# Combining the last expert pair's rows by a slot-by-token matrix product instead of a scatter through DRAM

## The chip, the cores and the metric

One NeuronCore of a Trainium2 chip runs the whole program. The metric is the device time of one execution in microseconds; a kernel's time is the median of its runs. The program works on five engines (TensorE, VectorE, ScalarE, GpSimd and SyncE, which only issues DMAs here) that meet through semaphores; each engine has its own instruction stream.

## What is computed

The reference is one transformer layer on 512 tokens of width 1024. The first half (a gated recurrence, a differential attention and a memory attention, then an output projection added to `x`) is not touched but for one wait. The second half is a mixture of 32 experts, of which every token uses two:

```python
combine = (one_hot(g_idx)[:, :, None] * (g_gate[:, None] * e_w)[:, None, :])
out = jnp.zeros_like(xt)
for g in range(N_GROUPS):
    h = jax.nn.silu(jnp.einsum('td,edf->tef', xt, wg[g])) * jnp.einsum('td,edf->tef', xt, wu[g])
    out = out + jnp.einsum('tef,efd->td', h * combine[:, g, :, None], wd[g])
x = x + out
```

## The kernel before, in words

The expert stage works on 16 pairs of experts, each expert with 64 slots, so that a pair fills the 128 partitions. One pass over the 16 pairs is a round; more rounds follow only where an expert has more than 64 tokens. How many are needed is counted on the chip (`count_rounds`, into `nr_i`). Round 0 is written out as straight code. Behind it, `all_rounds` puts a loop on every engine: the engine loads the count from `nr_i` (L452), and seven times (`Fori`, L453) tests whether the round is wanted (`If`, L454) and branches past the body where it is not. The body is the round written out once more. With these inputs one round is enough, so that every engine walks seven times past a body that it does not execute.

In a round, for each pair: VectorE builds a one-hot table (`one_hot`), TensorE turns it into slot indices (`slot_table`), VectorE writes them (`indices`), GpSimd gathers the pair's token rows from DRAM by an indirect DMA (`gather`), TensorE transposes them (`x_turn`) and multiplies them with the gate and up weights (`gate_up`, L1119), ScalarE and VectorE form the gated activation (`swish` L883, `gated_h` L1515), and TensorE multiplies by the down weights (`down`, L1144) into the two PSUM banks `po`. The result, 128 slots by 1024, is copied to `y_sb` in two halves, one by ScalarE (L897), one by VectorE (L1523). GpSimd then writes the 128 rows to the DRAM buffer `y_scratch` by an indirect DMA (`scatter`, L674). That buffer has two rows for each token, one for its first expert and one for its second, and over the 16 pairs every row is written once.

SyncE loads the weights ahead into six buffers (1 MB a DMA, L499 and L502), and is through with them some 45 us before the end. When all 16 scatters have landed, GpSimd sets `all_scattered` (L687 to L689), SyncE reads `y_scratch` back in eight DMAs of 512 KB (L562) into the tile `res`, which lies on two weight buffers that pair 15 does not use, VectorE adds the eight pieces to `x_sb` (L1553), and after every second add SyncE stores 128 rows of the result (L566). SyncE waits for these stores (`out_stored`), and all engines meet at the end of the block (L195).

At the start of the program GpSimd sets up constants (L590 to L604), and SyncE loads the weight chunks of the first half in order, the fourth of them when the first has been used up (L508). The first gate activation of ScalarE is at L763; it is the first to write the tile `ra`.

Of the kernel before, what the change touches and what calls it, by code (L numbers as in the profile page):

```python
# [5 lines left out]
P = 128  # L6
# [47 lines left out]
def build(nc, a, out):  # L54
# [140 lines left out]
    with ExitStack() as ctx:  # L195
# [76 lines left out]
        def table(*shape):  # L272
# [17 lines left out]
        rti = sb("rti", [P, 2, TB, 8], U32)  # L290
        carrier = sb("carrier", [1, 4])
        idx = sb("idx", [P, LISTS, 2], U32)
        gw = sb("gw", [P, LISTS, 1])
        nr_i = sb("nr_i", [P, 1], I32)
        cnt = sb("cnt", [P, 16])

        act = act_t.rearrange("p (k n) -> p k n", k=KT)

# [50 lines left out]
            sem(n) for n in ("wr_ready", "r_exp_in", "r_exp_out", "sel_ready", "cum_read", "nr_ready"))  # L350
        xg_clear, gu_done = sem("xg_clear"), sem("gu_done")
        xg_loaded = [sem(f"xg_loaded{g}") for g in range(2)]
        res_in = [[sem(f"res_in{b}_{c}") for c in range(2)] for b in tb]
        res_added, out_stored, all_scattered = sem("res_added"), sem("out_stored"), sem("all_scattered")
        carried = [sem("gather_carried"), sem("scatter_carried")]
# [92 lines left out]
        def all_rounds(eng, round_):  # L448
# [4 lines left out]
            with eng.Fori(1, ROUNDS) as r:  # L453
                with eng.If(r < rounds):  # L454
                    round_(r)

        def arrived(r, p, buffers, per_pair):
# [8 lines left out]
        def _(sync):  # L466
# [74 lines left out]
            def weights(r):  # L541
                if isinstance(r, int):
                    first_weights()
                else:
                    sync.wait_ge(y_done, r * PAIRS)
# [12 lines left out]
            sync.wait_ge(all_scattered, 1)  # L558
            y_v = y_dram.rearrange("(c t p) d -> c t p d", c=2, p=P)
            for b in tb:  # L560
                for c in range(2):
                    sync.dma_start(res[:, b, c, :], y_v[c, b]).then_inc(res_in[b][c], 16)  # L562
            o_v = out[0].rearrange("(t p) d -> t p d", p=P)
            for b in tb:
                sync.wait_ge(res_added, b + 1)
                sync.dma_start(o_v[b], x_sb[:, b, :]).then_inc(out_stored, 16)  # L566
            sync.wait_ge(out_stored, 16 * TB)

        @block.gpsimd  # L570
        def _(pool):
# [17 lines left out]
            def more_constants():  # L589
# [99 lines left out]
            pool.tensor_tensor(carrier[0:1, 2:3], half_neg[0:1, 0:1], half_neg[0:1, 0:1], ALU.mult).then_inc(all_scattered, 1)  # L689

        @block.scalar
        def _(act_e):
# [198 lines left out]
            def y_half(r, p):  # L892
                n = r * PAIRS + p
                act_e.wait_ge(y_done, n + 1)
                if not isinstance(n, int) or n >= 1:
# [12 lines left out]
        def _(pe):  # L908
# [202 lines left out]
            def gate_up(r, p):  # L1111

                n, u = r * PAIRS + p, p % 2
                pe.wait_ge(xt_ready, n + 1)
                pe.wait_ge(gate_up_in[p % RING], arrived(r, p, RING, 64))
                for k in range(KT):
                    for s in range(2):
# [15 lines left out]
            def down(r, p):  # L1133
# [12 lines left out]
                last.then_inc(y_done, 1)  # L1146

            def round_(r):
                for p in range(3):
                    slot_table(r, p)  # L1150
                x_turn(r, 0)
                for p in range(PAIRS):
# [4 lines left out]
                    if p + 3 < PAIRS:  # L1157
                        slot_table(r, p + 3)
                    down(r, p)
            all_rounds(pe, round_)  # L1160

        @block.vector
        def _(dve):
# [325 lines left out]
            def indices(r, p):  # L1490
# [3 lines left out]
                for s in range(2):  # L1494
                    half = slice(s * CAP, (s + 1) * CAP)
                    dve.tensor_scalar(idx[half, j, :], tab_bank[half, 3 * s:3 * s + 2], BIG, None, ALU.add)
                    ins = dve.tensor_copy(gw[half, j, :], tab_bank[half, 3 * s + 2:3 * s + 3])
                ins.then_inc(idx_ready, 1)
# [19 lines left out]
            def y_half(r, p):  # L1518
                n = r * PAIRS + p
                dve.wait_ge(y_done, n + 1)  # L1520
                if not isinstance(n, int) or n >= 1:
                    dve.wait_ge(scattered, n * 16)
                dve.tensor_copy(y_sb[:, 512:1024], po[1][:, :]).then_inc(y_copied1, 1)  # L1523

            def round_(r):
                if not isinstance(r, int):
                    dve.wait_ge(scattered, r * (16 * PAIRS))
                    dve.tensor_scalar(posm[:, :, :], posm[:, :, :], -float(CAP), None, ALU.add).then_inc(round_done, 1)
# [7 lines left out]
                if isinstance(r, int):  # L1536
                    count_rounds()
                for p in range(PAIRS):
                    if p + 3 < PAIRS:
                        one_hot(r, p + 3)  # L1540
                    gated_h(r, p)
# [4 lines left out]
                    y_half(r, p)  # L1546
            all_rounds(dve, round_)

            for b in tb:  # L1550
                for c in range(2):
                    dve.wait_ge(res_in[b][c], 16)
                    ins = dve.tensor_tensor(x_sb[:, b, :], x_sb[:, b, :], res[:, b, c, :], ALU.add)  # L1553
                    if c == 0:
                        link(ins)
                ins.then_inc(res_added, 1)

# [18 lines left out]
```

## Time and profile before

| | |
|---|---|
| median of three runs | 670.7 us (670.34 to 671.08) |
| the profiled execution's own time | 670.03 us |
| its span in the trace | 668.3 us |
| TensorE busy | 84% of the span |
| VectorE, ScalarE, GpSimd busy | 43%, 25%, 16% |
| HBM read and written | 142.15 MB and 12.58 MB |

### The profile page before, as it was taken

What the parts mean: (1) busy time and instruction counts of PE and PEld (TensorE: products, weight loads), DVE (VectorE), ACT (ScalarE), POOL (GpSimd) and SP (SyncE); (2) the same over time, 40 slices, a digit from 0 to 9 for tenths busy, and PEclk for the clock granted to TensorE, in tenths of its full rate; (3) what the DMA queues carried; (4) which work ended last, traced back from release to release, by engine and by line L of the source; (5) the groups of instructions that cost most, each with busy time, mean ns of one, the idle gap of its engine ahead of it and who ended that gap; (6) DMA issues with size and microseconds to landing.
All of it is one profiled execution on the core that took longest, in us unless ns stands there. A gap on an engine that the chain in (4) does not pass through costs nothing.

```text
span 668.3 us, 7103 instructions
## 1 busy us (share of the span) xinstructions
PE 561.4 (84%) x2497; PEld 336.8 (50%) x2497; DVE 287.0 (43%) x674; ACT 165.1 (25%) x327; POOL 104.8 (16%) x152
## 2 busy tenths in 40 slices
PE   3499999879999999899798669999998887888720
PEld 2378778667787754354464364445443333333200
DVE  4568644873536354566764552223222222211105
ACT  5244466633535222222311000101100000000000
POOL 2610032332112000100101110221221111110000
PEclk9599999889999999999989757999998898889875
DMA  8803340330302461000006982999999999999518
GB/s 315 284 3 127 95 157 0 127 126 1 126 1 84 168 243 72 2 31 1 32 1 270 414 340 103 419 420 418 419 419 420 420 417 422 419 419 419 238 61 338
DMA packets 33894, 146.87 MB, mean 220 GB/s; under 512 B 6235, under 2 KB 6398, under 8 KB 21566
## 3 DMA queue, kind: packets, MB, share of 16 engines
q1 hardware_dynamic: 28542, 135.60, 51.0%
q0 software_dynamic: 4736, 8.66, 3.6%
q10 hardware_dynamic: 576, 2.10, 0.8%
q8 instruction: 22, 0.36, 0.2%
q14 instruction: 18, 0.15, 0.1%
HBM read 142.15 MB, written 12.58 MB: 232 GB/s over the span
## 4 chain that ended last, share of the span: by engine, by line
PE 29%; SPq 16%; DMA 7%; DVE 5%; issue 4%; ACT 1%; POOL 0%; POOLq 0%; DVEq 0%; ACTq 0%
SPq L499 11%; PE pa L969 10%; PE pa L1119 8%; SPq L502 5%; DMA ring<-in_w_expert_up 4%; PE po L1144 3%; PE pt L919 2%; DMA ring<-y_scratch 2%; PE ps L1039 2%; PE ps L1014 2%; PE pt L1108 1%; PE ps L1098 1%; PE po L1025 1%; DMA work<-xn_scratch,idx 1%; DVE upper L1324 1%
## 5 line engine op out<-in xcount | busy, mean ns | idle before, releaser
L1119 PE MATMUL pa<-upper,work 128*64 128x512 f32 x176 | 86.9, 651 | 18.0 <-DMA act_t<-in_w_expert_up 8.4
L1119 PE MATMUL pa<-ring,work 128*64 128x512 f32 x256 | 85.6, 635 | 4.2 <-DMA ring<-in_w_expert_up 4.2
L969 PE MATMUL pa<-ring,upper 128*128 128x512 f32 x192 | 87.8, 601 | 0.0
L1515 DVE SCALAR_TENSOR_TENSOR memq<-memq,gw,pa 128x256 f32<-128x256 f32 x16 | 7.7, 480 | 130.2 <-ACT memq L883 130.2
L969 PE MATMUL pa<-ring_r 128*128 128x512 f32 x160 | 63.4, 396 | 0.0
L1119 PEld LDWEIGHTS pa<-upper,work 128*64 128x64 f32 x176 | 25.8, 151 | 74.6 <-issue 72.8
L969 PE MATMUL pa<-x_sb_r,ring_r 128*128 128x512 f32 x128 | 53.9, 421 | 4.1 <-DVE ring_r L1415 4.1
L969 PEld LDWEIGHTS pa<-ring,upper 128*128 128x128 f32 x192 | 35.1, 192 | 39.4 <-issue 39.4
L969 PE MATMUL pa<-x_sb_r,act_t_r 128*128 128x512 f32 x128 | 51.0, 398 | 0.0
L969 PE MATMUL pa<-ring_r,memq_r 128*128 128x512 f32 x128 | 42.6, 410 | 8.4 <-DVE act_t_r L1409 8.4
L654 POOL TENSOR_TENSOR carrier<-half_neg 1x1 f32<-1x1 f32 x32 | 10.9, 342 | 213.8 <-ACT gates_w L897 193.0
L883 ACT ACTIVATE memq<-pa 128x256 f32<-128x256 f32 x16 | 6.1, 383 | 148.8 <-PE pa L1119 148.8
L1119 PEld LDWEIGHTS pa<-ring,work 128*64 128x64 f32 x256 | 27.1, 146 | 28.0 <-issue 28.0
L1144 PE MATMUL po<-upper,memq 128*64 128x512 f32 x88 | 40.1, 598 | 0.9 <-ACT memq L890 0.9
L1144 PE MATMUL po<-ring,memq 128*64 128x512 f32 x128 | 40.2, 599 | 0.5 <-ACT memq L890 0.5
L1119 PE MATMUL pa<-act_t,work 128*64 128x512 f32 x80 | 38.3, 636 | 0.0
L919 PE MATMUL pt<-ident,upper 128*128 128x128 f32 x120 | 21.7, 311 | 19.3 <-DVE upper L1180 8.8
L969 PEld LDWEIGHTS pa<-ring_r 128*128 128x128 f32 x160 | 30.9, 193 | 6.9 <-issue 1.0
L1523 DVE COPY gates_w<-po 128x512 f32<-128x512 f32 x16 | 11.1, 692 | 51.9 <-PE po L1144 51.9
L969 PEld LDWEIGHTS pa<-ring_r,memq_r 128*128 128x128 f32 x128 | 25.4, 198 | 14.0 <-issue 8.6
L919 PEld LDWEIGHTS pt<-ident,upper 128*128 128x128 f32 x120 | 16.1, 167 | 28.4 <-issue 14.2
L969 PEld LDWEIGHTS pa<-x_sb_r,ring_r 128*128 128x128 f32 x128 | 24.8, 194 | 10.3 <-issue 5.6
(207 smaller groups left out, 941.8 us busy)
## 6 DMA issues: line engine op xcount, KB each, us to landing
ring<-in_w_expert_down SPq DMA_DIRECT2D x16, 1024.0 KB, 26.1
ring<-in_w_expert_gate SPq DMA_DIRECT2D x16, 1024.0 KB, 23.2
ring<-in_w_expert_up SPq DMA_DIRECT2D x16, 1024.0 KB, 26.2
ring<-in_w_in SPq DMA_DIRECT2D x6, 2048.0 KB, 8.7
upper<-in_w_expert_gate SPq DMA_DIRECT2D x11, 1024.0 KB, 23.9
upper<-in_w_expert_up SPq DMA_DIRECT2D x11, 1024.0 KB, 26.2
upper<-in_w_expert_down SPq DMA_DIRECT2D x11, 1024.0 KB, 26.1
ring<-in_w_out SPq DMA_DIRECT2D x3, 2048.0 KB, 8.7
```

What stands on the lines that cost most here:

```text
L499: sync.dma_start(slots[e % SLOTS][:, m * w:(m + 1) * w], v[e]).then_inc(gate_up_in[e // 2 % RING], 16)
L502: sync.dma_start(slots[e % SLOTS][:, 2 * w:3 * w], wd_v[e]).then_inc(down_in[e // 2 % RING], 16)
L654: pool.tensor_tensor(carrier[0:1, i:i + 1], half_neg[0:1, 0:1], half_neg[0:1, 0:1], ALU.mult).then_inc(carried[i], 1)
L919: last = pe.transpose(dst[0:src.shape[1], o:o + src.shape[0]], src, ident[0:src.shape[0], 0:src.shape[0]])
L969: last = pe.matmul(dst[:, :], x, y, start=(i == 0), stop=(i == len(pairs) - 1))
L1014: pe.matmul(dst[:, 0:(b + 1) * P], q_t[d, h, b * P:(b + 1) * P], k_t[d, h, 0:(b + 1) * P], start=True, stop=True).then_inc(ps_done, 1)
L1025: last = pe.matmul(po[(TB + b) % 2][:, h * HD:(h + 1) * HD], p_t[:, (nm + u) % 2, t * P:(t + 1) * P], v_sb[:, t, h * HD:(h + 1) * HD], sta ...
L1039: last = pe.matmul(dst[:, 0:NR], x2_t[b % 2][:, i, :], wr[:, i, :], start=(i == 0), stop=(i == KT - 1))
L1119: last = pe.matmul(pa[u][half, :].rearrange("p (w f) -> p w f", w=2), x_t[:, u, k, half], expert_gu(2 * p + s)[:, :, k, :], start=(k == 0) ...
L1144: last = pe.matmul(po[h][half, :], h_t[:, u, i, half], expert_d(2 * p + s)[:, i, h * 512:(h + 1) * 512], start=(i == 0), stop=(i == 1))
L1515: dve.scalar_tensor_tensor(h_sb, silu, gw[:, p % LISTS, :], pa[p % 2][:, FE:2 * FE], ALU.mult, ALU.mult).then_inc(h_ready, 1)
L1523: dve.tensor_copy(y_sb[:, 512:1024], po[1][:, :]).then_inc(y_copied1, 1)
```

## The change

The last pair's rows no longer go through DRAM. VectorE builds a matrix `place` of 128 slots by 512 tokens that is 1 where a slot belongs to a token (`places`: the token number of each slot, kept by `indices` in `slot_tok`, against a row of token numbers in `cmask`). ScalarE copies both halves of the pair's result to `y_sb`. TensorE multiplies `place` with `y_sb` in eight matrix products of 128x128 by 128x512 (`mix`), which alternate between two PSUM banks `pa`, and VectorE adds each product to `x_sb` (`add_mixed`).

The other 15 pairs are scattered as before. SyncE reads `y_scratch` back as soon as pair 14's scatter has landed, and VectorE adds these pieces (`add_scattered`) ahead of the products. Since the last pair's rows of `y_scratch` are no longer written, the whole buffer (4 MB) is filled with zeros at the start of the program, from a zeroed stretch of `ra`. The adds and the stores stand now inside round 0, ahead of the loop over the rounds, and GpSimd instead of SyncE waits for the stores. In the loop's body every pair is combined by the product, so that the bodies of VectorE and TensorE become longer; they are not executed with these inputs.

```diff
@@ SyncE, chunk loads of the first half
+                if c == RING:
+                    sync.wait_ge(zero_ready, 1)
+                    sync.dma_start(y_dram.rearrange("(n p) d -> p n d", p=P),
+                                   zeros.unsqueeze(1).to_broadcast([P, 2 * TB, D])).then_inc(y_zeroed, 16)
                 if c >= RING:
                     sync.wait_ge(pa_done, chunk_end(c - RING))
@@ SyncE, the end
-            all_rounds(sync, weights)
-            sync.wait_ge(all_scattered, 1)
...
+            def round_(r):
+                weights(r)
+                if isinstance(r, int):
+                    sync.wait_ge(scattered, 16 * (PAIRS - 1))
+                    for b in tb:
+                        for c in range(2):
+                            sync.dma_start(res[:, b, c, :], y_v[c, b]).then_inc(res_in[b][c], 16)
...
+                for b in tb:
+                    if isinstance(r, int):
+                        sync.wait_ge(mix_added, 2 * b + 2)
+                    sync.dma_start(o_v[b], x_sb[:, b, :]).then_inc(out_stored, 16)
+            all_rounds(sync, round_)
@@ GpSimd
                 pool.tensor_copy(tok[:, :], tok_i[:, :]).then_inc(more_consts, 1)
+                pool.memset(zeros, 0.0).then_inc(zero_ready, 1)
...
-                    scatter(r, p)
+                    if not on_chip(r, p):
+                        scatter(r, p)
...
-            pool.wait_ge(scattered, rounds * (16 * PAIRS))
+            pool.wait_ge(out_stored, rounds * (16 * TB))
@@ ScalarE
+                if (g, f) == ('ga', 0):
+                    act_e.wait_ge(y_zeroed, 16)
...
                 act_e.activation(y_sb[:, 0:512], po[0][:, :], ACT.Copy).then_inc(y_copied0, 1)
+                if isinstance(r, int) and on_chip(r, p):
+                    act_e.activation(y_sb[:, 512:1024], po[1][:, :], ACT.Copy).then_inc(y_copied1, 1)
@@ TensorE, behind down of the last pair
+            def mix(r, p):
+                n, m = r * PAIRS + p, mixes(r, p)
+                pe.wait_ge(y_copied0, n + 1)
+                pe.wait_ge(y_copied1, n + 1)
+                pe.wait_ge(place_ready, m + 1)
+                for b in tb:
+                    for h in range(2):
+                        i = 2 * b + h
+                        if i >= 2:
+                            pe.wait_ge(mix_added, m * (2 * TB) + i - 1)
+                        pe.matmul(pa[h][:, :], place[:, b * P:(b + 1) * P], y_sb[:, h * 512:(h + 1) * 512],
+                                  start=True, stop=True).then_inc(mixed, 1)
@@ VectorE
+            def add_mixed(r, p):
+                m = mixes(r, p)
+                if isinstance(r, int):
+                    dve.wait_ge(res_added, TB)
...
+                for b in tb:
+                    for h in range(2):
+                        o = slice(h * 512, (h + 1) * 512)
+                        dve.wait_ge(mixed, m * (2 * TB) + 2 * b + h + 1)
+                        dve.tensor_tensor(x_sb[:, b, o], pa[h][:, :], x_sb[:, b, o], ALU.add).then_inc(mix_added, 1)
...
+                    link(dve.tensor_copy(cmask[:, 0:CAP], iota_s[:, :]))
+                    link(dve.tensor_scalar(cmask[:, CAP:2 * CAP], iota_s[:, :], float(CAP), None, ALU.add))
```

The end of VectorE's stream, before: the last pair's `gated_h` and its half of the copy, then the loop over the rounds, and behind the loop the eight adds. The lines left out are the body of the loop.

```order
L1515 SCALAR_TENSOR_TENSOR memq<-memq,gw,pa 128x256 [waits ht_done,silu_ready]
L1523 COPY gates_w<-po 128x512 [waits scattered,y_done]
L452 TENSOR_LOAD nr_i [waits nr_ready]
L452 ISA x2
L453 UNCONDITIONAL_BRANCH
L454 COMPARE_AND_BRANCH
...
L453 COMPARE_AND_BRANCH
L1553 TENSOR_TENSOR x_sb<-x_sb,ring 128x1024 [waits res_in0_0]
L1553 TENSOR_TENSOR x_sb<-x_sb,ring 128x1024 [waits res_in0_1,dve_step]
```

And after the change, from the same `gated_h` on (L1565 there); of the eight adds of `add_scattered` the first and the last stand here.

```order
L1565 SCALAR_TENSOR_TENSOR memq<-memq,gw,pa 128x256 [waits ht_done,silu_ready]
L1593 TENSOR_TENSOR x_sb<-x_sb,ring 128x1024 [waits res_in0_0]
...
L1593 TENSOR_TENSOR x_sb<-x_sb,ring 128x1024 [waits res_in3_1,dve_step]
L1609 TENSOR_TENSOR x_sb<-pa,x_sb 128x512 [waits mixed,res_added]
L1609 TENSOR_TENSOR x_sb<-pa,x_sb 128x512 [waits mixed] x7
L456 TENSOR_LOAD nr_i [waits nr_ready]
L456 ISA x2
L457 UNCONDITIONAL_BRANCH
L458 COMPARE_AND_BRANCH
```

The eight adds have moved from behind the loop to ahead of it, the eight adds of the products stand between, and nothing is left behind the loop. The body that the branch passes over had 196 rows of this listing before and has 516 after.

The end of SyncE's stream, before: the last weight loads, the loop, then the read-back and the stores.

```order
L502 DMA ring<-in_w_expert_down 128x2048
L452 TENSOR_LOAD nr_i [waits nr_ready]
L452 ISA x2
L453 UNCONDITIONAL_BRANCH
...
L453 COMPARE_AND_BRANCH
L562 DMA ring<-y_scratch 128x1024 [waits all_scattered]
L562 DMA ring<-y_scratch 128x1024 x7
L566 DMA out<-x_sb 128x1024 [waits res_added] x4
L195 UNCONDITIONAL_BRANCH [waits out_stored]
```

And after the change, from the same load on (L514 there).

```order
L514 DMA ring<-in_w_expert_down 128x2048
L582 DMA ring<-y_scratch 128x1024 [waits scattered]
L582 DMA ring<-y_scratch 128x1024 x7
L588 DMA out<-x_sb 128x1024 [waits mix_added] x4
L456 TENSOR_LOAD nr_i [waits nr_ready]
L456 ISA x2
L457 UNCONDITIONAL_BRANCH
```

Here too the loop, which stood ahead of the read-back, stands now behind the last store.

## Rows read from the trace of the kernel before

**Rows 1.** The chain that ended last, in order of time: start us, us, what.

```profile
642.88 0.22 POOL y_scratch L674
...
648.54 0.34 SPq L562
...
651.93 10.97 DMA ring<-y_scratch
662.99 1.22 DVE x_sb L1553
```

**Rows 2.** Timeline of the last two pairs and the end, by engine.

```profile
625.22 1.00 POOL L674 DMA_INDIRECT y_scratch<-gates_w,idx  x1 [0.55 <-POOL carrier L654]
...
635.83 0.48 DVE L1515 SCALAR_TENSOR_TENSOR memq<-memq,gw,pa 128x256 f32<-128x256 f32 x1 [11.48 <-ACT memq L883]
641.04 0.60 ACT L897 ACTIVATE gates_w<-po 128x512 f32<-128x512 f32 x1 [3.75 <-PE po L1144]
...
652.20 2.52 DVE L1553 TENSOR_TENSOR x_sb<-x_sb,ring 128x1024 f32<-128x1024 f32 x2 [10.47 <-DMA ring<-y_scratch]
655.25 5.12 DVE L1553 TENSOR_TENSOR x_sb<-x_sb,ring 128x1024 f32<-128x1024 f32 x4 [0.53 <-DMA ring<-y_scratch]
```

**Rows 3.** DMA issues of 625 to 634 us: size, us to landing.

```profile
y_scratch<-gates_w,idx POOLq DMA_INDIRECT x1, 7.8
```

**Rows 4.** Landing times of all DMAs of `y_scratch`, then of `out`.

```profile
DMA to landing us min/median/max: 3.6/7.9/11.0
DMA to landing us min/median/max: 3.6/6.8/9.1
```

**Rows 5.** Durations of an add from PSUM and of like matrix products.

```profile
L1298 DVE TENSOR_TENSOR x_sb<-pa,x_sb x24: 683/691/692, 244.7 to 373.7; 128x512 f32<-128x512 f32 x24
L969 PE MATMUL pa<-ring,upper 128*128 128x512 f32 x192 | 87.8, 601 | 0.0
627.80 1.06 PE L1119 MATMUL pa<-upper,work 128*64 128x512 f32 x1
```

**Rows 6.** Stretches: busy us of PE, PEld, DVE, ACT, POOL; granted clock; DMA share, GB/s.

```profile
629.00:630.00 1.00, 1.00 (x4) 0.25 (x2) 0.00 (x0) 0.00 (x0) 0.00 (x0) 0.65 0.24 98
...
644.00:645.00 1.00, 0.00 (x0) 0.00 (x0) 0.00 (x0) 0.00 (x0) 0.00 (x0) 0.50 0.76 262
```

**Rows 7.** Lines L452, L453, L454, L195: ns min/median/max, first and last start.

```profile
L452 SPq TENSOR_LOAD <-nr_i x1: 477/477/477, 603.2 to 603.2; - x1
L452 DVEq TENSOR_LOAD <-nr_i x1: 540/540/540, 641.1 to 641.1; - x1
L453 SPq COMPARE_BRANCH  x7: 40/45/45, 604.8 to 608.7; - x7
L453 DVEq ALU_OP  x7: 40/40/52, 645.8 to 650.2; - x7
L453 DVEq COMPARE_BRANCH  x7: 50/56/72, 645.9 to 650.3; - x7
L454 PEldq COMPARE_BRANCH  x7: 221/221/3528, 638.5 to 646.4; - x7
L454 DVEq COMPARE_BRANCH  x7: 62/63/69, 642.1 to 649.9; - x7
L195 POOLq DRAIN  x1: 3259/3259/3259, 648.3 to 648.3; - x1
L195 SPq COMPARE_BRANCH  x1: 38/38/38, 667.9 to 667.9; - x1
```

**Rows 8.** DMA of the loop's stretch, 642 to 648 us, by queue.

```profile
q8 instruction: 1, 0.02, 1.5%
q14 instruction: 4, 0.03, 1.4%
```

**Rows 9.** The start: a stretch as in rows 6, and the first gate activations.

```profile
33.00:54.00 21.00, 20.29 (x97) 16.47 (x96) 14.02 (x24) 8.06 (x13) 2.23 (x4) 1.00 0.01 3
78.32 1.27 ACT L763 ACTIVATE upper<-ps,cols 128x512 f32<-128x512 f32 x2
```

More of the change, by code:

```diff
@@ L291, in build @@
         carrier = sb("carrier", [1, 4])
+        slot_tok, place = table(LISTS), table(S)
         idx = sb("idx", [P, LISTS, 2], U32)
@@ L455, in all_rounds, with on_chip, mixes @@
                     round_(r)
+        def on_chip(r, p):
+            return not isinstance(r, int) or p == PAIRS - 1
+        def mixes(r, p):
+            return 0 if isinstance(r, int) else r * PAIRS + p + 1 - PAIRS
         def arrived(r, p, buffers, per_pair):
@@ L554, in weights @@
                     load_down(2 * p + 1)
-            all_rounds(sync, weights)
-            sync.wait_ge(all_scattered, 1)
             y_v = y_dram.rearrange("(c t p) d -> c t p d", c=2, p=P)
-            for b in tb:
-                for c in range(2):
-                    sync.dma_start(res[:, b, c, :], y_v[c, b]).then_inc(res_in[b][c], 16)
             o_v = out[0].rearrange("(t p) d -> t p d", p=P)
[L564 to L567, printed above, removed]
+            def round_(r):
[5 more added lines that the diff above has]
+                            sync.dma_start(res[:, b, c, :], y_v[c, b]).then_inc(res_in[b][c], 16)
+                else:
+                    sync.wait_ge(mix_added, mixes(r, PAIRS) * 2 * TB)
+                for b in tb:
[3 more added lines that the diff above has]
+            all_rounds(sync, round_)
         @block.gpsimd
@@ L1115, in gate_up @@
                 pe.wait_ge(gate_up_in[p % RING], arrived(r, p, RING, 64))
+                if not isinstance(r, int):
+                    pe.wait_ge(mix_added, mixes(r, p) * (2 * TB))
                 for k in range(KT):
@@ L1496, in indices @@
                     dve.tensor_scalar(idx[half, j, :], tab_bank[half, 3 * s:3 * s + 2], BIG, None, ALU.add)
+                    if on_chip(r, p):
+                        dve.tensor_scalar(slot_tok[half, j:j + 1], tab_bank[half, 3 * s:3 * s + 1], BIG, None, ALU.add)
                     ins = dve.tensor_copy(gw[half, j, :], tab_bank[half, 3 * s + 2:3 * s + 3])
@@ L1520, in y_half, with places, add_scattered @@
                 dve.wait_ge(y_done, n + 1)
-                if not isinstance(n, int) or n >= 1:
+                if not isinstance(n, int):
+                    dve.wait_ge(mixed, mixes(r, p) * (2 * TB))
+                elif n >= 1:
                     dve.wait_ge(scattered, n * 16)
                 dve.tensor_copy(y_sb[:, 512:1024], po[1][:, :]).then_inc(y_copied1, 1)
+            def places(r, p):
+                n, m = r * PAIRS + p, mixes(r, p)
+                dve.wait_ge(idx_ready, n + 1)
+                if not isinstance(r, int):
+                    dve.wait_ge(mixed, m * (2 * TB))
+                for b in tb:
+                    ins = dve.tensor_scalar(place[:, b * P:(b + 1) * P], cmask[:, :], slot_tok[:, p % LISTS:p % LISTS + 1], -float(b * P),
+                                            ALU.subtract, ALU.is_equal)
+                ins.then_inc(place_ready, 1)
+            def add_scattered():
+                for b in tb:
+                    for c in range(2):
+                        dve.wait_ge(res_in[b][c], 16)
+                        ins = dve.tensor_tensor(x_sb[:, b, :], x_sb[:, b, :], res[:, b, c, :], ALU.add)
+                        if c == 0:
+                            link(ins)
+                    ins.then_inc(res_added, 1)
+            def add_mixed(r, p):
+                m = mixes(r, p)
+                if isinstance(r, int):
+                    dve.wait_ge(res_added, TB)
+                else:
+                    dve.wait_ge(mix_added, m * (2 * TB))
+                for b in tb:
+                    for h in range(2):
+                        o = slice(h * 512, (h + 1) * 512)
+                        dve.wait_ge(mixed, m * (2 * TB) + 2 * b + h + 1)
+                        dve.tensor_tensor(x_sb[:, b, o], pa[h][:, :], x_sb[:, b, o], ALU.add).then_inc(mix_added, 1)
             def round_(r):
                 if not isinstance(r, int):
-                    dve.wait_ge(scattered, r * (16 * PAIRS))
+                    dve.wait_ge(out_stored, r * (16 * TB))
                     dve.tensor_scalar(posm[:, :, :], posm[:, :, :], -float(CAP), None, ALU.add).then_inc(round_done, 1)
@@ L1545, in round_ @@
                         indices(r, p + 3)
-                    y_half(r, p)
-            all_rounds(dve, round_)
[L1550 to L1556, printed above, removed]
+                    if not on_chip(r, p):
+                        y_half(r, p)
+                    elif isinstance(r, int):
+                        add_scattered()
+                    else:
+                        y_half(r, p)
+                    if on_chip(r, p):
+                        add_mixed(r, p)
+            all_rounds(dve, round_)
 def kernel(**inputs):
```

16 lines of the change are left out of this document (13 added, 3 removed).

## The prediction, made before the changed kernel ran

> **What bounds the kernel now.** I read the chain of waits first, from its end. The last 25 us are one chain on which no engine computes much: the last pair's copy ends, GpSimd issues the scatter at 642.88, SyncE can issue the first read-back only at 648.54, the read-back holds the chain for 10.97 us, and the last add of VectorE ends at 662.99 + 1.22 = 664.2 [rows 1]. The last store and the meeting of the engines fill the rest up to 668.3. The timeline then shows what could run earlier: pair 14's scatter was issued at 625.22, VectorE's last piece of work for pair 15 before the copy starts at 635.83, ScalarE's copy at 641.04 [rows 2]. So 15 of the 16 scatters were long done when the read-back waited for the sixteenth, and VectorE stood idle for 10.47 us ahead of its first add. The third view is the rows of the loop over the rounds. They are not busy time and show in no share, but every engine walks through that loop between pair 15 and the end [rows 7]. Before, all of them do so under the scatter and the read-back; the change moves VectorE's and SyncE's walk behind their last useful work. Nothing ahead of pair 15 is meant to change, so I work out the end anew.
>
> **Read-back and first adds.** Pair 14's scatter is unchanged: issued at 625.22, landed 7.8 us later [rows 2, 3], at 633.0. SyncE is through with the weights (its loop before began at 603.2 [rows 7]) and issues the eight reads at once, at 633.1. From the first issue to the first add it took 652.20 - 648.54 = 3.7 us before, and the third add came 655.25 - 652.20 = 3.05 us after the first [rows 1, 2]. So the first add starts at 636.8. `gated_h` ends at 635.83 + 0.48 = 636.3, so VectorE is free; its four `place` operations fall into its wait of 11.48 us ahead of `gated_h` [rows 2]. The third add starts at 639.85, and six more at 5.12/4 = 1.28 us each [rows 2] end at 647.5. The other bound: the last piece landed 651.93 + 10.97 - 648.54 = 14.4 us after the first issue [rows 1], with stores of the result in between; at that pace it lands at 647.5, and the adds end at 648.7. I take 647.5, because no store is under way yet.
>
> **Copies and products.** `down` of pair 15 does not move, so ScalarE copies from 641.04, two halves of 0.60 us [rows 2], to 642.2. That takes the place of the scatter's issue. Products 0 and 1 are done before 644, and VectorE is the later one: it reaches `add_mixed` at 647.5. An add of this form takes 0.69 us. A product of this form takes 0.60 us at full clock and 1.06 us at half (that row is of a half-array product of the same number of columns) [rows 5]. As there are two banks, product i + 2 waits for add i. At full clock VectorE sets the pace, about 0.7 us an add, and the eighth starts at 647.5 + 7 x 0.7 = 652.4. At half clock two adds take 0.69 + 1.06 + 0.15 (three hand-overs of 0.05, an estimate), 0.95 each, and the eighth starts at 654.15. Which clock? After `down`, which ended at 641, TensorE had nothing to do, and from 644 on its granted clock stands at 0.50; between 629 and 630 (0.65) it was coming back from such a gap, in a row of products without a pause that had begun at half speed by 627.80 [rows 5, 6]. In the changed kernel it has only two products between 642 and 647.5, so the first ones after that run at the lower level, 1.2 GHz, and the last perhaps not. I take 653.5 for the start of the last add, nearer to half clock.
>
> **What ends last.** Here the hidden cost comes out. VectorE's load of the round count started at 641.1, as its copy was dispatched, and its last branch stands at 650.3 + 0.05: 9.25 us [rows 7]. Of these the first pass took 3.7 us (branch at 642.1, next instruction of the loop at 645.8), and the other six 0.73 us each (645.8 to 650.2). TensorE's first branch took 3.53 us in one row; SyncE's whole loop, from 603.2 to 608.75, took only 5.55 us. While this went on, the instruction queues moved five packets [rows 8], so I read the long first pass as a fetch of code. The Trainium skill (Runtime: NRT & Kernel Launch, "Instruction fetch mechanics") says that a taken branch whose target lies outside the two pages of code that are held must wait for a DMA of the target; by that rule, which VectorE's and TensorE's rows agree with, the change pays one such fetch behind its last add, and a longer body does not alter its price. In the changed kernel VectorE comes to this loop with its last add, at 653.5, and leaves it at 662.75. From SyncE's last branch to the end of the span took 668.3 - 667.9 = 0.4 us [rows 7]; for VectorE I take 0.3, as it has no wait ahead of its drain. The end is 653.5 + 9.25 + 0.3 = **663.05**.
>
> The other paths end earlier. The last store is issued when the last add ends, at 654.25, and lands 3.6 us later (the shortest of its rows [rows 4]; in the chain it was the last store), at 657.9. GpSimd then has its small operation and a drain, which took 3.26 us before [rows 7]: 661.4. SyncE's loop: 654.3 + 0.45 + 5.55 + 0.4 = 660.7. TensorE sends its last product some 0.7 us ahead of VectorE's last add, and its loop is as long (branches from 638.5 to 646.4, VectorE's from 642.1 to 649.9 [rows 7]), so it ends ahead of VectorE.
>
> **What I cost at nothing, and its cover.** The zero fill (4 MB) is issued at about 32 us, when the DMA queues stand idle: between 33 and 54 us their share is 0.01, and GpSimd, which clears the source, is busy for 2.23 of 21 us [rows 9]. At the pace of the read-back (three pieces of 512 KB in the row above: two in 3.05 us, 344 GB/s) it lasts 12.2 us, to about 45. ScalarE's new wait for it stands ahead of 78.32 [rows 9], and the weight load behind it on SyncE's queue waits for the first chunk to be used up anyway. It would have to run at below 90 GB/s (4.19 MB in 46 us) to hold up the gate. The extra small operations of VectorE (two more in `indices` of the last pair, two for `cmask`) fall into its waits, such as the 11.48 us of [rows 2].
>
> **The sum.** 668.3 - 663.05 = 5.25 us off the span; the profiled execution's own time goes from 670.03 to 664.8. The median of the runs was 0.67 us above that execution, so the median becomes 665.4.
>
> **Bounds.** Full clock throughout: last add at 652.4, end at 661.95, median 664.3. Half clock throughout and the slower read-back (+1.2): last add at 655.3, end at 664.9, median 667.25. A fetch that is slowed by the stores, which move data at the same time, could add up to 1 us, by choice: nothing in the trace shows a fetch beside a full DMA load. The likeliest case alone spans 664.3 to 667.3.
>
> **Rivals.**
> *The loop is no longer the end.* If VectorE's fetch does not recur, its loop costs what SyncE's does, 5.55 us, and GpSimd's path ends last: 661.4 + 0.2 = 661.6, median 664.0; if GpSimd's drain was long only because the scatter was still young, SyncE's path, 660.7, median 663.1. For it: SyncE shows no long first pass. Against it: the two engines with long bodies both show it [rows 7], and their bodies grow.
> *The read-back comes late.* If pair 14's scatter lands only after 11.0 us, the largest of the rows [rows 4], everything from the read-back on moves by 3.2 us: end 666.25, median 668.6. Against it: that scatter has a row of its own with 7.8, and nothing beside it changes.
> *Slower.* VectorE needs the fetch on each of its seven passes and not only on the first, because the two ends of its loop, with a longer body between them, are no longer held together. Six more passes at 3.7 - 0.7 = 3.0 us are 18 us: end 681, median 683. It decides from two such passes on (5.25/3.0 = 1.75). Against it: the other six passes of VectorE took 0.73 us each, and TensorE's shortest and middle ones 0.22 us in that branch [rows 7]. The Trainium skill (Runtime: NRT & Kernel Launch, "Instruction fetch mechanics") would allow it: only two pages are held, so a loop whose ends touch three of them would pay on every pass; no run here shows one.
> *The change does nothing.* If VectorE reached its eight adds of the products only at 658.8, the end would be as before; for that the read-back would have to be as late as 11 us more than worked out, and it has no wait that could do it.
>
> **Chances.** The sum as worked out: 0.72. The loop not the end: 0.13. A late read-back, or another cost of 1.5 to 4 us: 0.10. Slower: 0.03. No change: 0.02. So faster by over 0.2% (1.3 us, about what a measurement of this kernel can tell from no change): 0.95; within 0.2%: 0.02; slower: 0.03. The range takes in the likeliest case and most of the first rival: 663.0 to 667.5.
>
> **What would show it.** Right: reads of `y_scratch` issued at 633, the eight big adds from 636.8 to 647.5 almost without a gap, half-speed products between 648 and 653, the last store issued near 654.3 and landed some 5 us ahead of the end, and VectorE's loop rows as the last ones, with one pass of about 3.7 us. Wrong: a span that ends with GpSimd's drain (first rival), a gap ahead of the big adds (second), several long passes in one loop (third), or the gate at 78 waiting for the zero fill.

## The result and the profile after

| | before | changed |
|---|---|---|
| median of 20 runs each | 670.58 us (668.53 to 672.55) | 669.0 us (666.06 to 670.71) |
| profiled execution: own time, span | 670.03, 668.3 us | 666.88, 665.1 us |

The ratio of the times is 0.997, 95% interval 0.996 to 0.9981: faster, by 1.6 us. Forecast were 5.25 us and a range of 663.0 to 667.5, so the sign held and the size was three times too large.

Executions differ by some us ahead of the tail: over the twelve traces of this case the last `down` ended between 639.1 and 642.8 us. Part of that is there before the expert stage (its first `gate_up` started at 404.1 us in the one trace here and at 400.8 in the other). What the change is meant to touch is the tail, from the end of the last `down` product to the end of the span, and it is compared by itself here. Before, `down` ended at 641.0 and the tail was 27.3 us. After, the first row below gives 638.64 + 0.59 = 639.2, and the tail is 665.1 - 639.2 = 25.9 us: 1.4 us less, in line with the medians. The changed trace thus runs 1.75 us ahead of the one before, and times of the forecast have to be read with that shift.

The timeline of the changed kernel, TensorE first (start us, us, engine, line, operation), then the read-back issues and VectorE from its last `gated_h` on:

```profile
638.64 0.59 PE L1176 MATMUL po<-upper,memq 128*64 128x512 f32 x1
...
640.47 1.96 PE L1191 MATMUL pa<-gates_w,memq 128*128 128x512 f32 x4 [1.23 <-ACT gates_w L925]
646.76 8.50 PE L1191 MATMUL pa<-gates_w,memq 128*128 128x512 f32 x12 [4.33 <-DVE x_sb L1609]
```

```profile
L582 SPq DMA_DIRECT2D ring<-y_scratch x8: 326/432/552, 630.9 to 634.3; - x8
```

```profile
634.07 0.48 DVE L1565 SCALAR_TENSOR_TENSOR memq<-memq,gw,pa 128x256 f32<-128x256 f32 x1 [11.04 <-ACT memq L909]
634.56 1.23 DVE L1593 TENSOR_TENSOR x_sb<-x_sb,ring 128x1024 f32<-128x1024 f32 x1
...
638.37 7.61 DVE L1593 TENSOR_TENSOR x_sb<-x_sb,ring 128x1024 f32<-128x1024 f32 x6 [1.20 <-DMA ring<-y_scratch]
646.02 1.29 DVE L1609 TENSOR_TENSOR x_sb<-pa,x_sb 128x512 f32<-128x512 f32 x2
648.87 0.69 DVE L1609 TENSOR_TENSOR x_sb<-pa,x_sb 128x512 f32<-128x512 f32 x1 [1.57 <-PE pa L1191]
650.58 0.69 DVE L1609 TENSOR_TENSOR x_sb<-pa,x_sb 128x512 f32<-128x512 f32 x1 [1.01 <-PE pa L1191]
652.29 0.69 DVE L1609 TENSOR_TENSOR x_sb<-pa,x_sb 128x512 f32<-128x512 f32 x1 [1.02 <-PE pa L1191]
653.39 0.69 DVE L1609 TENSOR_TENSOR x_sb<-pa,x_sb 128x512 f32<-128x512 f32 x1 [0.41 <-PE pa L1191]
...
655.30 0.69 DVE L1609 TENSOR_TENSOR x_sb<-pa,x_sb 128x512 f32<-128x512 f32 x1 [0.36 <-PE pa L1191]
```

The read-back starts at 630.9, where it started at 648.54 before [rows 1], and all eight of its adds are over at 646.0. So much came as planned. But the eight adds of the products do not follow each other at VectorE's pace: ahead of each of the last six stands a wait for TensorE, and the eight take 9.3 us from the first start to the last. TensorE's rows say why: the counts are x4 and x12, sixteen MATMUL records for eight products. Each float32 product is two of them.

The granted clock of TensorE in that time (columns as in [rows 6], the clock is the third from the right):

```profile
645.00:646.00 1.00, 0.00 (x0) 0.00 (x0) 0.98 (x1) 0.00 (x0) 0.00 (x0) 0.89 0.00 0
646.00:647.00 1.00, 0.24 (x1) 0.24 (x2) 0.98 (x2) 0.00 (x0) 0.00 (x0) 0.50 0.00 0
...
651.00:652.00 1.00, 1.00 (x2) 0.29 (x1) 0.27 (x1) 0.00 (x0) 0.00 (x0) 0.50 0.00 0
652.00:653.00 1.00, 1.00 (x3) 0.34 (x1) 0.69 (x1) 0.00 (x0) 0.00 (x0) 0.70 0.89 360
653.00:654.00 1.00, 1.00 (x3) 0.34 (x2) 0.61 (x1) 0.00 (x0) 0.00 (x0) 1.00 0.41 164
```

TensorE stood still from 642.4 to 646.8, its clock fell to 1.2 GHz, and it came back to 2.4 GHz in the slice from 652 to 653, after products that had begun at 646.8. While it was low, an add came every 1.71 us; after that, every 0.85 to 1.1 us. From 647 to 652 TensorE was busy for all of 5.00 us: at the lower clock it did not wait for VectorE at all, and the 1.71 us are the length of a product.

The end of the span in the sequencers' rows (ns min/median/max, first and last start), which answer to [rows 7]:

```profile
L456 DVEq TENSOR_LOAD <-nr_i x1: 799/799/799, 655.3 to 655.3; - x1
L457 DVEq ALU_OP  x7: 40/40/52, 660.3 to 664.7; - x7
L458 PEldq COMPARE_BRANCH  x7: 221/221/3565, 655.2 to 663.1; - x7
L458 DVEq COMPARE_BRANCH  x7: 63/63/69, 656.6 to 664.4; - x7
L195 POOLq DRAIN  x1: 3187/3187/3187, 659.5 to 659.5; - x1
L195 SPq DRAIN  x1: 13/13/13, 662.1 to 662.1; - x1
L195 DVEq DRAIN  x1: 17/17/17, 664.9 to 664.9; - x1
```

VectorE takes up the loop with its last add, at 655.3, and leaves it at 664.85, the first pass again 3.7 us (656.6 to 660.3). GpSimd's drain ends at 662.7, SyncE's and TensorE's walks at 662.1 and 663.8. So VectorE's walk past a loop body that nobody executes is what ends last, as forecast.

### The profile page after: what moved, and what is told of

It is laid out like the page before. It is cut to its first block, busy times and chain, and to the rows that moved or that the text cites. A ratio compares the mean times of both kernels' runs of the same rounds, so it can differ in the third digit from the quotient of the medians.

```text
span 665.1 us, 7151 instructions
## 1 busy us (share of the span) xinstructions
PE 571.8 (86%) x2513; PEld 338.2 (51%) x2513; DVE 293.0 (44%) x689; ACT 165.7 (25%) x328; POOL 104.7 (16%) x151
## 4 chain that ended last, share of the span: by engine, by line
PE 29%; SPq 13%; issue 8%; DVE 6%; DMA 6%; ACT 1%; POOL 0%; POOLq 0%; ACTq 0%; DVEq 0%
SPq L511 9%; PE pa L999 9%; PE pa L1151 8%; DMA act_t<-in_w_expert_up 5%; SPq L514 4%; PE po L1176 3%; PE pt L949 2%; PE ps L1044 2%; PE ps L1069 1%; PE pt L1138 1%; PE ps L1128 1%; DVE upper L1372 1%; PE po L1055 1%; DVE act_t L1383 1%; DMA work<-xn_scratch,idx 1%
## 5 line engine op out<-in xcount | busy, mean ns | idle before, releaser
L1565 DVE SCALAR_TENSOR_TENSOR memq<-memq,gw,pa 128x256 f32<-128x256 f32 x16 | 7.7, 480 | 130.4 <-ACT memq L909 130.4
L1151 PEld LDWEIGHTS pa<-upper,work 128*64 128x64 f32 x176 | 25.9, 151 | 73.1 <-issue 71.4
## 6 DMA issues: line engine op xcount, KB each, us to landing
upper<-in_w_expert_down SPq DMA_DIRECT2D x11, 1024.0 KB, 25.6
```

The lines of the kernel that those rows point to most:

```text
L1151: last = pe.matmul(pa[u][half, :].rearrange("p (w f) -> p w f", w=2), x_t[:, u, k, half], expert_gu(2 * p + s)[:, :, k, :], start=(k == 0) ...
L1565: dve.scalar_tensor_tensor(h_sb, silu, gw[:, p % LISTS, :], pa[p % 2][:, FE:2 * FE], ALU.mult, ALU.mult).then_inc(h_ready, 1)
```

## Experiments

Theory 1: the sum missed by the length of a product, which with two banks stands in turn with the adds. Theory 2: the sum missed by the loop behind the adds (its fetch is dearer beside the stores), or by GpSimd's drain. The tail is again the time from the end of `down` to the end of the span in the profiled execution. Each ratio is to runs of the kernel before in the same sitting; their median was 669.98 us beside x_f32r, x_guard, x_actwait and x_before_zero, 671.45 beside x_best and x_best2, and 670.6 otherwise. So a difference between two changed kernels is read from the ratios too, and not from the medians alone.

| kernel | median us | ratio to before, 95% interval | tail us |
|---|---|---|---|
| before | 670.6 | | 27.3 |
| changed | 669.0 | 0.997 (0.996 to 0.9981) | 25.9 |
| x_banks: a PSUM bank for each product | 662.99 | 0.9877 (0.9853 to 0.9901) | 19.1 |
| x_busy: idle products keep TensorE going | 666.99 | 0.994 (0.992 to 0.996) | 23.7 |
| x_f32r: products of one record each | 665.51 | 0.9924 (0.99 to 0.9949) | 23.2 |
| x_noloop: changed, no loop | 665.99 | 0.9929 (0.9903 to 0.9955) | 22.4 |
| x_guard: changed, one test ahead of the loop | 667.29 | 0.9961 (0.994 to 0.9981) | 23.5 |
| x_actwait: changed, GpSimd's drain early | 669.71 | 0.9985 (0.9966 to 1.0004) | 25.6 |
| x_before_noloop: before, no loop | 668.18 | 0.9969 (0.9952 to 0.9986) | 24.3 |
| x_before_zero: before, with the zero fill | 670.89 | 1.0006 (0.999 to 1.0023) | 27.0 |
| x_best: x_banks, x_guard and x_actwait | 659.9 | 0.9823 (0.9801 to 0.9844) | 15.7 |
| x_best2: the same, adds in another order | 660.0 | 0.9823 (0.9805 to 0.984) | 16.5 |

### A bank for each product (x_banks)

```diff
+        def mix_bank(r, i):
+            return (pa + pt + ps + po)[i] if isinstance(r, int) else pa[i % 2]
-                        if i >= 2:
+                        if i >= 2 and not isinstance(r, int):
                             pe.wait_ge(mix_added, m * (2 * TB) + i - 1)
...
-                        pe.matmul(pa[h][:, :], place[:, b * P:(b + 1) * P], y_sb[:, h * 512:(h + 1) * 512],
+                        pe.matmul(mix_bank(r, i)[:, :], place[:, b * P:(b + 1) * P], y_sb[:, h * 512:(h + 1) * 512],
...
-                        dve.tensor_tensor(x_sb[:, b, o], pa[h][:, :], x_sb[:, b, o], ALU.add).then_inc(mix_added, 1)
+                        dve.tensor_tensor(x_sb[:, b, o], mix_bank(r, 2 * b + h)[:, :], x_sb[:, b, o], ALU.add).then_inc(mix_added, 1)
```

Expected: 

> The changed kernel, with each of the eight products in a PSUM bank of its own (all eight banks are free by then), so that no product waits for an add. Theory 1 (the sum missed by the products: a float32 product is two matrix passes and not one, and with two banks it stands in series with the adds): products run from 640.5 while VectorE still adds the read-back, the eight adds follow each other at 0.61 us from 646.0, the last starts near 650.3 instead of 655.3, and the span falls by 5.0 us (to about 660 in a profile like the changed kernel's, some 664 us in the median). Theory 2 (the sum missed by the loop behind the adds, which is dearer beside the stores than it was alone): the adds end earlier but the loop's fetch takes the gain back; span falls by less than 1.5 us.

Measured: the products run in one row while VectorE still adds the read-back, and the adds follow without a gap; here are the last products and the first and last adds.

```profile
645.45 1.88 PE L1194 MATMUL pt<-gates_w,memq 128*128 128x512 f32 x4
647.17 1.88 PE L1194 MATMUL ps<-gates_w,memq 128*128 128x512 f32 x4
648.89 1.88 PE L1194 MATMUL po<-gates_w,memq 128*128 128x512 f32 x4
...
648.77 1.29 DVE L1612 TENSOR_TENSOR x_sb<-pa,x_sb 128x512 f32<-128x512 f32 x2
...
652.37 1.28 DVE L1612 TENSOR_TENSOR x_sb<-po,x_sb 128x512 f32<-128x512 f32 x2
```

Four records, two products, start every 1.72 us, 0.86 a product, and the granted clock is 1.00 from 643 to 651 us: TensorE no longer stands still ahead of the adds. The last add starts 10.5 us after the end of `down` (16.1 in the changed kernel), and the time falls by 6 us against the changed kernel. Theory 1 holds, and theory 2 is out as the main cause. This edit takes the length of the products and the fall of the clock off the path together; x_busy and x_f32r take one of them each. The fall is a little more than the 5 us of the expectation, and the sequencers' rows show where from:

```profile
L456 DVEq TENSOR_LOAD <-nr_i x1: 1128/1128/1128, 650.8 to 650.8; - x1
...
L195 POOLq DRAIN  x1: 3189/3189/3189, 658.1 to 658.1; - x1
L195 SPq DRAIN  x1: 13/13/13, 660.1 to 660.1; - x1
L195 DVEq DRAIN  x1: 17/17/17, 660.7 to 660.7; - x1
```

VectorE's sequencer took up the loop at 650.8, two microseconds ahead of the start of the last add. The last product had just ended (648.89 + 1.88 = 650.77), so no add had a wait left to hold it. Its walk ended at 660.7, and GpSimd's drain (658.1 + 3.2 = 661.3) became the last.

### TensorE kept at full clock (x_busy)

```diff
+                        if i == 2 and isinstance(r, int):
+                            for _ in range(5):
+                                pe.matmul(pt[0][:, :], place[:, 0:P], y_sb[:, 0:512], start=True, stop=True)
```

Expected: 

> The changed kernel with five idle products into an unused bank between the second and the third product, so that TensorE does not stand still from 642.4 to 646.8. If the half clock of the products 3 to 6 is worth what the rows say (1.71 us from add to add at half, about 0.95 at full): granted clock 1.0 throughout, last add some 2.3 us earlier, time 2 us lower. If the clock falls all the same, or the hand-over between the engines and not the product sets the pace: within 0.5 us of the changed kernel.

Measured: the granted clock stays at 1.00, and an add comes every 0.86 to 1.05 us.

```profile
646.00:650.00 4.00, 3.53 (x9) 1.37 (x8) 3.19 (x4) 0.00 (x0) 0.00 (x0) 1.00 0.02 6
```

```profile
650.74 0.69 DVE L1612 TENSOR_TENSOR x_sb<-pa,x_sb 128x512 f32<-128x512 f32 x1 [0.62 <-PE pa L1194]
651.60 0.69 DVE L1612 TENSOR_TENSOR x_sb<-pa,x_sb 128x512 f32<-128x512 f32 x1 [0.17 <-PE pa L1194]
652.65 0.69 DVE L1612 TENSOR_TENSOR x_sb<-pa,x_sb 128x512 f32<-128x512 f32 x1 [0.36 <-PE pa L1194]
```

2.0 us less than the changed kernel (0.994 against 0.997 of the time before), as expected. Of the 3.3 us by which the products ran longer than forecast, the lower clock alone does not account for all: at full clock the row from first to last add is 6.6 us (648.83 to 655.42), still more than the 4.9 that the forecast had for full clock.

### Products of one record each (x_f32r)

```diff
+        place_r = memq_r[:, o_place:o_place + S]
+        y_sb_r = gates_w_r[:, :, :, :].rearrange("p g f n -> p (g f n)")
...
-                act_e.activation(y_sb[:, 0:512], po[0][:, :], ACT.Copy).then_inc(y_copied0, 1)
+                act_e.activation((y_sb_r if rounded else y_sb)[:, 0:512], po[0][:, :], ACT.Copy).then_inc(y_copied0, 1)
...
-                        pe.matmul(pa[h][:, :], place[:, b * P:(b + 1) * P], y_sb[:, h * 512:(h + 1) * 512],
+                        pe.matmul(pa[h][:, :], (place_r if isinstance(r, int) else place)[:, b * P:(b + 1) * P],
+                                  (y_sb_r if isinstance(r, int) else y_sb)[:, h * 512:(h + 1) * 512],
```

Expected: 

> The changed kernel with the last pair's product taken in the shorter float32r form, one matrix pass instead of two, still in two banks and still in turn with the adds (the last pair's rows are rounded to that form, so the result differs in the low digits). If the length of the product sets the pace of the adds: 0.6 to 0.8 us from add to add instead of 1.3, last add some 4 us earlier, time 3.5 to 4.5 us less than the changed kernel. If the hand-over between the engines sets the pace: less than 1.5 us.

Not shown here: `place` is written through `place_r` too. The last pair's rows are rounded to the shorter form, so that the result differs in its low digits.

Measured: a product is one record, eight in all, of 0.79 us at 1.2 GHz (the granted clock is 0.50 from 647 to 656), and a pair of adds starts every 1.58 us, 0.79 an add, although the banks and the waits are those of the changed kernel.

```profile
L1196 PE MATMUL pa<-gates_w_r,memq_r x8: 388/793/797, 643.2 to 654.6; 128*128 128x512 f32 x8
```

```profile
650.82 1.39 PE L1196 MATMUL pa<-gates_w_r,memq_r 128*128 128x512 f32 x2 [6.92 <-DVE x_sb L1615]
...
651.65 1.29 DVE L1615 TENSOR_TENSOR x_sb<-pa,x_sb 128x512 f32<-128x512 f32 x2 [0.29 <-PE pa L1196]
653.23 1.29 DVE L1615 TENSOR_TENSOR x_sb<-pa,x_sb 128x512 f32<-128x512 f32 x2 [0.29 <-PE pa L1196]
```

So the length of the product and not the hand-over had set the pace of the changed kernel. Here the forecast's own form of the sum holds: add, product and hand-overs shared by two banks are (0.69 + 0.79 + 0.1)/2 = 0.79 us; with its 1.06 us for a float32 product it had come to 0.95. The time is 3.5 us below the changed kernel's by the medians and 3.1 by the ratios, a little less than expected by the latter. The eight adds took 5.3 us from the first start to the last instead of 9.3, 4 us less; in the profiled execution they began 1.3 us later after `down`, behind a read-back that was 1.7 us later.

### The loop taken away, and tested once (x_noloop, x_guard)

```diff
-            rounds = eng.value_load(nr_i[0:1, 0:1], min_val=0, max_val=ROUNDS)
-            with eng.Fori(1, ROUNDS) as r:
-                with eng.If(r < rounds):
-                    round_(r)
```

```diff
-            with eng.Fori(1, ROUNDS) as r:
-                with eng.If(r < rounds):
-                    round_(r)
+            with eng.If(rounds > 1):
+                with eng.Fori(1, ROUNDS) as r:
+                    with eng.If(r < rounds):
+                        round_(r)
```

Expected without the loop: 

> The changed kernel without the loop over further rounds on any engine (leaves out the rounds that these inputs don't need; the result stays the reference's here). If VectorE's walk past the loop's body is what ends last: the end moves to the next path, GpSimd's drain of 3.2 us behind the landing of the last store (659.5 + 0.1 + 3.2 + 0.2 = 663.0 against 665.1), a gain of 2.1 us. If the loop were hidden: no change. If nothing else lay behind the adds, the gain would be 9 us.

Expected with one test: 

> The changed kernel with one test around the loop (rounds > 1), so that an engine jumps once over the whole loop instead of walking past its body seven times; all rounds are still there. If VectorE's walk ends last, it shrinks from 9.5 us to about 5 us (load, one branch, one fetch of 3.6 us), and the end moves to GpSimd's drain behind the last store, as without the loop: 2 to 3 us less than the changed kernel. If the fetch happens again at the end of the block, or GpSimd's drain had been last already: within 0.7 us of the changed kernel.

Measured: 3.0 and 1.7 us less than the changed kernel by the medians, 2.7 and 0.6 by the ratios, 3.5 and 2.4 in the tail. The interval of x_guard's ratio overlaps with the changed kernel's, so that its gain is shown by the trace and not by the time. In both traces GpSimd's drain is now the last (here of x_guard):

```profile
L195 POOLq DRAIN  x1: 3189/3189/3189, 659.2 to 659.2; - x1
L195 DVEq DRAIN  x1: 57/57/57, 659.7 to 659.7; - x1
```

659.2 + 3.2 = 662.4, and the span is 662.6. So VectorE's walk was the end of the changed kernel, and with the walk shortened the drain, which had ended some 2 us ahead of it, takes over. Counted from the end of `down`, the drain began 1.3 and 0.2 us earlier than in the changed kernel; the other 2.2 us of the tail in both are those by which VectorE's walk had outlasted the drain (664.9 against 662.7). In x_guard VectorE's walk took 5.0 us (654.7 to 659.7) and not 9.5.

### GpSimd's drain moved (x_actwait)

```diff
-            pool.wait_ge(out_stored, rounds * (16 * TB))
-            pool.tensor_tensor(carrier[0:1, 2:3], half_neg[0:1, 0:1], half_neg[0:1, 0:1], ALU.mult).then_inc(out_seen, 1)
+            act_e.wait_ge(out_stored, rounds * (16 * TB))
+            act_e.activation(carrier[0:1, 2:3], half_neg[0:1, 0:1], ACT.Copy).then_inc(out_seen, 1)
```

Expected: 

> The changed kernel with the wait for the stores on ScalarE instead of GpSimd, so that GpSimd's drain of 3.2 us lies some 30 us earlier. If VectorE's walk past the loop ends last: within 0.7 us of the changed kernel (the drain ended 2 us ahead of the end). If the drain ended last: 2 us or more less.

Measured: no difference from the changed kernel (669.71 against 669.0; the intervals of the ratios overlap), with VectorE's drain the last row, 5.4 us behind ScalarE's:

```profile
L195 ACTq DRAIN  x1: 231/231/231, 662.7 to 662.7; - x1
...
L195 DVEq DRAIN  x1: 17/17/17, 668.1 to 668.1; - x1
```

### The kernel before without the loop, and with the zero fill (x_before_noloop, x_before_zero)

The first has the edit of x_noloop. The second adds to the kernel before the zeroing `memset`, the 4 MB DMA and ScalarE's wait, and nothing else.

Expected without the loop: 

> The kernel before without the loop over further rounds on any engine (leaves out the rounds that these inputs don't need). In it only GpSimd's walk could stand in the chain: issue of the scatter at 642.58, landing 3.8 us later at 646.4, but GpSimd is through with its loop only at 648.2. If so, the read-back starts 1.8 us earlier and the time falls by 1.8 us. If the scatter's landing is what the chain waits for: no change.

Expected with the zero fill: 

> The kernel before with only the zero fill added (GpSimd's clearing, the 4 MB write on SyncE's queue, ScalarE's wait ahead of the first gate activation). If the fill is hidden as worked out: no change (within 0.2%). If it delays code or weights of the first half: slower by what it delays, at most its 13 us.

Measured: without the loop 2.4 us less in the median, 3.0 in the tail. GpSimd's operation behind the last scatter now starts at 645.50, 3.24 us after the scatter's issue at 642.26, and it was held by the DMA:

```profile
645.50 0.18 POOL L685 TENSOR_TENSOR carrier<-half_neg 1x1 f32<-1x1 f32 x1 [2.25 <-DMA y_scratch<-gates_w,idx]
```

In the kernel before it stood at 648.33, behind the loop. So the kernel before had the same cost at another place: its tail was not only the scatter's flight. The forecast had every engine's walk hidden there, "under the scatter and the read-back"; GpSimd's was not. With the zero fill there is no measurable change (ratio 1.0006, 0.999 to 1.0023). In the changed kernel the fill landed 13.0 us after its issue at 31.8, against 12.2 worked out.

### The costs taken out together (x_best, x_best2)

x_best has the edits of x_banks, x_guard and x_actwait; further rounds are still there. x_best2 also puts the adds into another order:

```diff
-                        add_scattered()
+                        add_scattered((0, 1, 2))
+                        add_mixed(r, p, (0, 1))
+                        add_scattered((3,))
+                        add_mixed(r, p, (2, 3))
```

Expected: 

> Eight banks, one test around the loop, and ScalarE's wait for the stores, together; all rounds are still there. If the three costs behind the adds were products in turn with the adds, the walk past the loop, and GpSimd's drain, nothing but the last store's landing is left behind the last add: 3 us less than with eight banks alone, near 660 us, 11 us below the kernel before. If something else stands behind the stores (TensorE's fetch, the meeting of the engines): no less than 662.5 us.

Expected of the other order: 

> The same, with VectorE's adds in the order: read-back of token blocks 0 to 2, products of blocks 0 and 1, read-back of block 3, products of blocks 2 and 3, so that the first two stores leave earlier and the last finds the queue emptier. If the last store's landing is slow for the stores ahead of it (4.4 us with eight banks against 3.5 us in the changed kernel): 0.5 to 1 us below the former; if not, or if VectorE now waits for a product: no difference.

Measured: 659.9 us, 0.9823 of the time before (0.9801 to 0.9844), 9 us below the changed kernel by the medians. Behind the last store's landing only ScalarE's small operation is left, and the span ends at 658.1:

```profile
657.35 0.20 ACT L938 ACTIVATE carrier<-half_neg 1x1 f32<-1x1 f32 x1 [13.77 <-DMA out<-x_sb]
```

```profile
L195 DVEq DRAIN  x1: 57/57/57, 656.7 to 656.7; - x1
L195 ACTq DRAIN  x1: 231/231/231, 657.4 to 657.4; - x1
```

The other order gives nothing (660.0). In that execution pair 14's scatter was issued later (630.9 us against 626.5), so that the read-back and the adds began 1.5 us later; whether the emptier store queue is worth half a microsecond is below what these runs can tell.

## Why the prediction was wrong, step by step

Times from the end of `down` (641.0 in the forecast, 639.2 in the trace):

| step | forecast | measured |
|---|---|---|
| first read-back issued | -7.9 | -8.3 |
| first big add starts | -4.2 | -4.7 |
| big adds end | +6.5 | +6.8 |
| last add of a product starts | +12.5 | +16.1 |
| VectorE's walk past the loop | 9.25 us | 9.55 us |
| end of the span | +22.05 | +25.9 |

**The step that failed** is "A product of this form takes 0.60 us at full clock and 1.06 us at half". These are rows of one MATMUL record, and a float32 product is two. The row itself told it: [rows 5] has x192 for L969, and the code behind it makes 3 x 4 x 2 = 24 tiles of four products each, 96. With two records a product has 1.71 us of TensorE at 1.2 GHz and 0.86 at 2.4 (the changed kernel's adds, x_banks' rows). From the first to the last add the forecast had 6.0 us, between its bounds of 4.9 and 6.65; it took 9.3. These 3.3 us are nearly the whole miss of 3.85; 0.3 come from the big adds, 0.3 from the load of the round count (0.80 us against 0.54). With the length of a product the step behind it fails too: the forecast had VectorE set the pace at full clock, 0.7 us an add, and the two engines in turn at the lower, 0.95. In the traces TensorE alone sets it at the lower clock (1.71), and the two engines in turn at the full one (0.86 to 1.05 in x_busy). x_f32r, with one record a product, brings the adds to 0.79 us apart, and x_banks takes the products out of the way altogether.

**The clock.** Right in kind: TensorE fell to 1.2 GHz while it waited for the big adds, and came back within the products. The forecast weighed the two levels with the wrong length; x_busy shows the lower level to be worth 2 us here.

**What ends last.** Right: VectorE's walk, with one pass of 3.7 us. What is read as a fetch of code was no dearer beside the last store: 3.7 us at 656.6, and 3.7 before. This agrees with the rule of the Trainium skill (Runtime: NRT & Kernel Launch, "Instruction fetch mechanics") that the forecast used: the body that is passed over had grown from 196 to 516 listed rows, and the price stayed that of one fetch. That the long pass is a fetch remains a reading: the instruction queues moved five packets between 655 and 661 us, as in [rows 8], and none between 650 and 655, but TensorE's long branch lies in the same stretch. Of the rivals, the first (GpSimd's drain) lay 2.2 us behind (662.7 against 664.9), and x_noloop and x_guard show it taking over. The late read-back, the repeated fetch (the six later passes took 0.76 us each) and the exposed zero fill did not occur.

**The range.** Its upper bound, 667.5, used the same short product. Half clock throughout with products of 1.71 us would have put the last add at 647.5 + 0.7 + 6 x 1.71 = 658.5, the end at 668.1 and the median at 670.4. A range with that bound would have held the result.

## What to carry to other kernels

Work that alternates with another engine over two buffers goes at the larger of two paces: the longer engine's own time (1.71 us), or half the sum of both with the hand-overs (0.79 in x_f32r). Where more buffers are free (eight PSUM banks here, at the end of the program), the earlier work can run ahead while the other engine is still busy; that was worth 6 us, of which x_busy puts 2 down to the clock. And whatever is written behind the last useful instruction (a loop that is passed over, a drain, a wait on the slowest engine to meet the others) is on the path, whether it shows as busy time or not: 9 us of such things lay between the medians of the changed kernel and x_best, the products' waits among them.

## What the runs showed of the hardware that was not expected

- VectorE's sequencer runs ahead of the engine as long as no wait holds it. It took up the loop when the last product ended: in x_banks at 650.8 us (product 650.77), two microseconds ahead of the start of the last add, and in the changed kernel at 655.3, with the last add, which had waited for its product.
- GpSimd's drain at the end of the block took 3.19 us in the changed kernel, 36 us after the issue of its last scatter, and 3.26 us in the kernel before. So these 3.2 us are not the flight of a scatter just issued. Begun within a microsecond of the last scatter's issue it took 8.46 us in x_best (from 627.3), where ScalarE's wait for the stores had taken GpSimd's place and its length was off the path; it ended 1.4 us after SyncE had issued the first read, that is, after that scatter had landed (634.34), and as long after it in x_best2 and x_actwait. What the 3.2 us consist of is not settled.
- A store of 512 KB landed in 2.6 us (the last of the four in 3.5) in the changed kernel, where the four stores were issued over 9 us, and in 3.6 to 4.4 us in x_banks, where they followed each other in 4 us; the shortest row of the kernel before had 3.6 [rows 4].
